# A weight stream whose blocks lie in memory as two slabs of 4 KB rows

### What is the reference?

```python
# layer 0
z = rms_norm(h, norm_g[0]) @ w_in_ab[0]             # 4096 x 8704
q, k, v, gate_a, u_b, gate_b = split(z)
y_a = window_attention(q, k, v, rel_bias, sinks) * silu(gate_a)
y_b = multiscale_pool(u_b, w_pool[0], pool_scale[0]) * silu(gate_b)   # 4 x (512 x 512)
h = h + concatenate([y_a, y_b]) @ w_out_ab[0]       # 4096 x 4096
# layer 1
val, glu_gate, gate_c = split(rms_norm(h, norm_g[1]) @ w_in_c[0])     # 4096 x 12288
y_c = conformer_conv(val, glu_gate, dw_w[0], dw_b[0], ln_g[0], ln_b[0]) * silu(gate_c)
h = h + y_c @ w_out_c[0]                            # 4096 x 4096
return rms_norm(h, final_norm_g)[:, 16:]
```

### What does the change do?

The host lays each chunk out as two slabs, one behind the other: slab f holds, for every partition, the half f of its row, 1024 values or 4 KB. The transfer of a chunk then reads two pieces of 4 KB for every partition, 512 KB apart, in place of one of 8 KB. The slot in SBUF receives the same values at the same places, and the number of transfers and their bytes stay.

```diff
--- before.py
+++ after.py
@@ -268,7 +268,8 @@
             for c in range(CHUNKS):
                 if c >= RING:
                     sp.wait_ge(chunks_used, c - RING + 1)
-                sp.dma_start(raw[:, c % RING, :], wstream[c]).then_inc(raw_full[c % RING], 16)
+                sp.dma_start(raw[:, c % RING, :].rearrange("p (f n) -> p f n", f=2),
+                             wstream[c].rearrange("f p n -> p f n")).then_inc(raw_full[c % RING], 16)
             for m in range(2):
                 sp.wait_ge(out_ready[m], 1)
                 sp.dma_start(out[:, m, :], gf[:, m, :]).then_inc(out_done, 16)
@@ -933,7 +934,7 @@
         [np.concatenate([wq, kv])[order], two(w_ab[:, 4608:6656], 2), two(w_ab[:, 2560:4608], 2)]
         + [two(np.concatenate([wp[2 * n], wp[2 * n + 1]], 1), 1) for n in range(2)]
         + [two(w_ab[:, 6656:8704], 2), two(a["w_out_ab"][0], 4), two(glu, 8), four(w_c[:, 2 * D:]),
-           four(a["w_out_c"][0])])
+           four(a["w_out_c"][0])]).reshape(-1, P, 2, CH // 2).transpose(0, 2, 1, 3)
 
     def chan(v):
         return v.reshape(-1, P).T
```

### Where does the old version spend its time?

The page is one execution under the profiler, slowest core; times in us unless marked ns, Lnnn a source line. Parts: engine busy times, 40 slices in busy tenths (PEclk is TensorE's granted clock), DMA queues, the critical chain, the costliest instruction groups (busy, mean ns, idle before and its releaser), DMA issues.

```text
span 1485.1 us, 10182 instructions; the slowest of 8 cores (1467.4 to 1485.1 us)
## 1 busy us (share of the span) xinstructions
PE 1096.9 (74%) x4600; PEld 323.6 (22%) x4600; DVE 191.3 (13%) x250; ACT 59.0 (4%) x112; POOL 0.5 (0%) x6
## 2 busy tenths in 40 slices
PE   5989998877777777777777777665658765666565
PEld 3347532222211111112111111111104310000000
DVE  6430060000000000001004004031040100000000
ACT  3000000010000000000000000000000000000000
POOL 0000000000000000000000000000000000000000
PEclk9888888788778888788888888999955756655555
DMA  9999799999999999999999999999999999999995
GB/s 287 336 335 331 224 337 341 333 339 338 335 337 329 341 337 335 338 337 333 341 332 341 332 340 338 333 340 327 338 335 328 338 339 334 339 333 338 333 339 212
DMA packets 68627, 488.30 MB, mean 329 GB/s; under 512 B 7908, under 2 KB 8036, under 8 KB 9704
## 3 DMA queue, kind: packets, MB, share of 16 engines
q1 hardware_dynamic: 67680, 486.31, 97.3%
q10 hardware_dynamic: 904, 1.34, 0.3%
HBM read 487.10 MB, written 0.52 MB: 328 GB/s over the span
## 4 chain that ended last, share of the span: by engine, by line
DMA 81%; PE 18%; DVE 0%; issue 0%; ACT 0%; SPq 0%; ACTq 0%
DMA raw<-w_stream 80%; PE ps L308 11%; PE ps L411 2%; PE ps L430 1%; PE ps L414 1%; PE ps L413 1%; DMA work<-x_t 1%; PE ps L323 0%; DVE work L618 0%; SPq L267 0%; PE ps L391 0%; PE ps L392 0%; PE ps L318 0%; PE ps L363 0%; ACT work L780 0%
## 5 line engine op out<-in xcount | busy, mean ns | idle before, releaser
L308 PE MATMUL ps<-raw,own 128*64 128x512 f32 (+1 forms) x2304 | 610.0, 746 | 236.9 <-DMA raw<-w_stream 234.7
L308 PEld LDWEIGHTS ps<-raw,own 128*64 128x64 f32 (+1 forms) x2304 | 137.0, 147 | 678.0 <-DMA raw<-w_stream 461.5
L308 PE MATMUL ps<-raw,work 128*64 128x512 f32 x800 | 230.6, 712 | 55.6 <-DMA raw<-w_stream 54.7
L308 PE MATMUL ps<-raw,q 128*32 128x512 f32 x512 | 117.9, 1012 | 74.5 <-DMA raw<-w_stream 74.5
L308 PEld LDWEIGHTS ps<-raw,work 128*64 128x64 f32 x800 | 58.0, 154 | 217.9 <-DMA raw<-w_stream 117.6
L308 PEld LDWEIGHTS ps<-raw,q 128*32 128x32 f32 x512 | 12.6, 137 | 178.0 <-DMA raw<-w_stream 173.2
L701 DVE SCALAR_TENSOR_TENSOR work<-ps,root,work 128x512 f32<-128x512 f32 x4 | 3.0, 752 | 293.7 <-ACT work L854 293.7
L712 DVE TENSOR_TENSOR work<-work,cols 128x3968 f32<-128x3968 f32 x8 | 34.3, 4291 | 45.0 <-ACT work L763 44.8
L714 DVE TENSOR_REDUCE work<-work 128x128 f32<-128x3968 f32 x8 | 34.3, 4286 | 0.3
L411 PE MATMUL ps<-work,raw 128*128 128x208 f32 x128 | 33.8, 394 | 0.7 <-DMA raw<-w_stream 0.7
L411 PEld LDWEIGHTS ps<-work,raw 128*128 128x128 f32 x128 | 27.1, 222 | 11.7 <-issue 8.7
(11 more groups left out here) (109 smaller groups left out, 285.5 us busy)
## 6 DMA issues: line engine op xcount, KB each, us to landing
raw<-w_stream SPq DMA_DIRECT2D x460, 1024.0 KB, 28.9
work<-x_t SPq DMA_DIRECT2D x8, 416.0 KB, 10.7
cols<-cols_in ACTq DMA_DIRECT2D x1, 568.0 KB, 10.6
out_t<-gf SPq DMA_DIRECT2D x2, 256.0 KB, 2.2
mats<-mats_in ACTq DMA_DIRECT2D x1, 256.0 KB, 10.1
cols<-cols_in ACTq DMA_DIRECT2D x1, 256.0 KB, 11.4
oh<-one_hot ACTq DMA_DIRECT2D x1, 198.5 KB, 6.5
relb<-rel_b ACTq DMA_DIRECT2D x4, 4.0 KB, 8.0
```

Of the source, the lines that this page charges most:

```text
L308: mm = nc.tensor.matmul(ps[rows * s:rows * s + rows, bank, :], stationary(kb, s), w, start=kb == 0 and onto is None, stop=kb == k_blocks - 1)
```

### How fast was the old version?

| | |
|---|---|
| time, median of 3 runs | 1479.71 us (1474.53 to 1487.14) |
| span of the profiled execution, slowest core | 1485.1 us (all cores 1467.4 to 1485.1) |
| read from HBM by that core | 487.10 MB |
| mean rate over the span | 329 GB/s |
| TensorE busy (matmul) | 1096.9 us, 74% |
| VectorE busy | 191.3 us, 13% |
| ScalarE busy | 59.0 us, 4% |

### What was predicted before the run?

The prediction took the weight stream to bound the kernel. Its one term, 3,680 more packets per engine times their unhidden fixed cost, was put at 6 us, giving 1486 us, with 1468 to 1532 us as the range.

### Faster or slower?

Run time went up by 2.1%.

The changed kernel takes 1509.62 us (median, 1508.43 to 1516.97), the kernel before 1481.61 us on the same chip: ratio 1.0213, 95% interval 1.0176 to 1.0249, 28.0 us more.

What follows compares the result with a forecast made beforehand.

Steps and rivals of the forecast that it cites:

- The frame: Whole kernel: only the weight stream's rate counts; the change costs 3,680 times the unhidden fixed cost of a packet.
- the cost was taken to hide: Weight stream: if shared memory sets 336 GB/s, the fixed cost hides in each packet's time; 6 us kept.
- The ceiling: Short packets at 12 to 14 us: about 12 ns fixed per packet, 44 us in all, nearer a ceiling.
- The doubled work of forming packets: Issue of the weight transfers: lies behind transfers in flight for 28.9 us, so nothing is added.
- The other side: Mid-stream: two slabs spread over memory better, 341 GB/s throughout, 21 us gained, 1458 us; faster by over 1% 0.14.

### Why was the prediction right in its frame and too small in its size?

**The main cause.** The kernel is bound by its weight stream, and each further piece of a transfer takes some 7 to 9 ns of a DMA engine's time that nothing hides. The change cuts 58,880 rows of 8 KB into two pieces of 4 KB, 3,680 more for each of the 16 engines; the 28.0 us by which it is slower (1509.62 against 1481.61 us, ratio 1.0213, interval 1.0176 to 1.0249) are 7.6 ns for each. With pieces of 2 KB, three times as many were added, and the kernel lost 77.2 us, 7.0 ns for each. These times are of the slowest core, which in some executions also loses time to a lower clock; by the median over all cores the pieces of 2 KB cost 87.8 us, 7.9 ns for each, and pieces of 4 KB on the same chip 7.7 and 7.9 ns.

**The frame was right.** The prediction took the rate of the stream for the only thing that counts, found no other cost in the change, and made the sum 3,680 times the unhidden fixed cost of a packet. The trace after has the same bytes, exactly 58,880 more packets, engines 99.4% busy from 400 to 800 us, and 329 in place of 336 GB/s there.

**The step that failed: the cost was taken to hide.** The forecast was 1486 us, with 6 us for this cost; it measured 28.0 us. From the start of the kernel, where short rows move at 303 GB/s, the prediction read 12 ns per packet, 44 us, called it a ceiling, and kept only 6 us of it, because memory that all cores read might set the rate and hide a fixed cost inside each packet's time. The ceiling held: 7 to 9 ns were measured. The hiding did not happen. It is true that something shared sets the rate: one core running alone streams 8 KB rows at 421 GB/s, and only 336 to 340 beside the seven others. But the fixed cost adds to the transfer's time in both cases: alone, two pieces took 320.7 ns and one row 311.5; with eight cores, 398.8 and 390.1. The time lost was 32.3 us alone and 28.0 us with eight. So a bound from the neighbours gave no slack to put the cost in; some two thirds of the 44 us came. That 1509.62 us still lies in the stated range, 1468 to 1532 us, is because the range left room for the whole 44 us (some 1524 us); the outcome that was held most likely, within 1% (chance 0.50), did not come, and slower by over 1% (0.36) did. The 12 ns were a rough reading from 2 us of the trace, not a measurement of this cost. Why the engine doesn't overlap this time with waiting for memory, no run shows.

The Trainium skill, in "DMA: Bandwidth & Descriptors", section "Why small descriptors are slow (HBM only)", states a fixed overhead of about 3 cycles per packet in the engine. The runs agree that there is a fixed part, and measure it at 7 to 9 ns per piece; whether it is the same overhead, no run shows. The table of specifications of the same page gives 512 B as the least transfer for line rate. Here the measurement decides otherwise for the kernel's time: pieces of 4 KB cost 2.1% and pieces of 2 KB 5.3%.

**The doubled work of forming packets** was said to lie behind transfers in flight, and did. It showed, as issues on SyncE of 2,891 ns (median) in place of 328, and as fewer transfers in flight, but in mid-stream the DMA engines stayed 99.4% busy. A ring of 7 slots in place of 10, with rows of 8 KB, put less in flight than the change does, kept 340 GB/s in mid-stream, and the kernel took 1.0040 of the time before (0.9994 to 1.0085).

**The other side**, a better spread of the two slabs over the memory, did not come. Nor do the slabs cost by their distance: with the second half 12 KB from the first the kernel took 1.0180 of the time before (1.0132 to 1.0228), and with memory untouched and only the slot in SBUF cut in two, 1.0173 (1.0114 to 1.0232). Whether the distance adds a few tenths of a per cent on top stays open.

### What carries over to other kernels?

In a kernel bound by its DMA stream, count the pieces per engine and add a fixed time for each, even when a neighbour's traffic seems to set the rate; here it was 7 to 9 ns, so 8 KB in two pieces cost about 2%. A piece ends wherever the row breaks on either side: cutting the destination in SBUF costs as much as cutting the source in memory. A stretch of the same trace with shorter rows gave the order of the size beforehand: 12 ns were read there and 7 to 9 measured.

### What did the runs show of the hardware?

Cutting only the destination doubled the packets of the transfer, though every row in memory was whole: 127,507 on the page in place of 68,627, as many as with the two slabs. And transfers of twice the pieces take longer to issue while others are in flight: the same 1 MB took SyncE 0.33 us with 128 rows and 2.9 us (median) with 256 pieces, while the queue stayed 99.4% busy.

Cores slow down in pairs, by their granted clock: in five of the six traces with all cores at work, one or two pairs lay at 0.81 to 0.84 of full speed from 140 to 200 us. With the second half of each row 12 KB behind the first, the spans of all cores in the profiled execution were:

```profile
core 0: 1481.6 us, clock 0.879
core 1: 1482.4 us, clock 0.876
core 2: 1494.8 us, clock 0.857
core 3: 1494.9 us, clock 0.852
core 4: 1483.4 us, clock 0.867
core 5: 1483.3 us, clock 0.870
core 6: 1491.7 us, clock 0.830
core 7: 1491.0 us, clock 0.833
```

The pairs lie up to 13 us apart, and the late ones, cores 2 and 3 and cores 6 and 7, have the lower clocks. The engine view of 140 to 200 us shows where they lose it, here for core 1 and then core 3 (the last three numbers are the granted clock, the DMA share and GB/s):

```profile
140.00:200.00 60.00, 53.69 (x291) 24.41 (x289) 28.87 (x48) 6.10 (x16) 0.00 (x0) 1.00 1.00 329
140.00:200.00 60.00, 60.00 (x254) 31.07 (x252) 13.05 (x26) 6.10 (x16) 0.00 (x0) 0.83 0.84 271
```

TensorE is busy all the time at 0.83 (1.00 is its upper level), gives slots of the ring back late, and the stream moves 271 GB/s in place of 329, some 11 us of streaming in that stretch. From 400 to 800 us both cores move the same (334 and 333 GB/s), so it is not the memory that sets the pairs apart. The clock of core 3 fell between 30 and 50 us, after TensorE had been busy 8.9 of 10 us; core 1 was as busy (8.8 of 10) and kept 1.00. Why a pair's clock falls, no run shows.

The Trainium skill, in "HBM Reference", section "Specifications (TRN2)", says that the two cores of a pair share a memory of some 716 GB/s, 358 for each. The runs agree in kind: 421 GB/s for a core alone and 336 to 340 with all eight at work; no run had just the two cores of one pair at work.
